# Token-major residual in the last layers of a one-core transformer kernel

**Trace summary.** One profiled execution on the slowest core, in us unless ns is written; L12 is line 12 of the kernel. 1 busy time (PEld: TensorE's weight loads), 2 busy tenths in 40 slices (PEclk: granted clock), 3 DMA queues, 4 the chain that ended last, 5 costly groups with the idle time before them and its releaser, 6 DMA issues.

```text
span 2572.8 us, 38064 instructions
## 1 busy us (share of the span) xinstructions
PE 2430.2 (94%) x15566; PEld 1772.3 (69%) x15566; DVE 1079.0 (42%) x1567; ACT 673.6 (26%) x829; POOL 42.2 (2%) x34
## 2 busy tenths in 40 slices
PE   7999899999999999999989899779999799998998
PEld 5667644444444444444449899779988799998998
DVE  7773311111111111111137565666564455575653
ACT  2121300000000000000034443444343443434442
POOL 0000000000000000000000000000000000000000
PEclk9999899999999999999999999989999899999999
DMA  8464389999999999999964355335443144543451
GB/s 355 146 233 183 141 356 421 422 422 422 422 422 422 422 422 422 422 422 422 422 291 164 142 185 187 132 111 180 181 147 146 66 173 185 182 148 131 181 182 78
DMA packets 93763, 676.41 MB, mean 263 GB/s; under 512 B 10452, under 2 KB 11096, under 8 KB 11640
## 3 DMA queue, kind: packets, MB, share of 16 engines
q1 hardware_dynamic: 92592, 673.36, 65.8%
q10 hardware_dynamic: 1096, 1.97, 0.2%
HBM read 674.23 MB, written 1.06 MB: 262 GB/s over the span
## 4 chain that ended last, share of the span: by engine, by line
PE 77%; DMA 13%; DVE 6%; ACT 2%; issue 1%; SPq 0%; POOL 0%; DVEq 0%; ACTq 0%; POOLq 0%
PE psum L765 13%; PE psum L457 13%; PE psum L458 13%; PE psum L459 13%; DMA ring<-in_w_exp 13%; PE psum L790 6%; PE psum L749 3%; PE psum L532 2%; PE psum L633 2%; PE psum L471 2%; DVE arena L1442 2%; PE psum L800 1%; DVE arena L1436 1%; PE psum L671 1%; DVE arena_parts L1442 1%; DVE x L1436 1%
## 5 line engine op out<-in xcount | busy, mean ns | idle before, releaser
L458 PE MATMUL psum<-arena_parts,ring_parts 128*128 128x256 f32 x2832 | 809.3, 286 | 0.0
L457 PE MATMUL psum<-h_parts,ring_parts 128*128 128x256 f32 x1920 | 555.2, 289 | 39.2 <-DVE arena_parts L1442 37.9
L458 PEld LDWEIGHTS psum<-arena_parts,ring_parts 128*128 128x128 f32 x2832 | 552.5, 195 | 0.2
L368 DVE TENSOR_TENSOR ring_parts<-ring,ring_parts 128x2048 fp32r<-128x2048 f32 x181 | 414.5, 2291 | 324.6 <-ACT ring_parts L1237 320.1
L459 PE MATMUL psum<-h_parts,ring_parts 128*128 128x256 f32 x1920 | 548.0, 285 | 0.0
L765 PE MATMUL psum<-ring,arena 128*64 128x512 f32 x2176 | 487.0, 598 | 5.1 <-DMA ring<-in_w_exp 5.1
L457 PEld LDWEIGHTS psum<-h_parts,ring_parts 128*128 128x128 f32 x1920 | 373.6, 195 | 49.5 <-issue 32.1
L459 PEld LDWEIGHTS psum<-h_parts,ring_parts 128*128 128x128 f32 x1920 | 373.6, 195 | 0.0
L1237 ACT ACTIVATE ring_parts<-ring 128x2048 fp32r<-128x2048 f32 x181 | 342.3, 1904 | 71.2 <-DMA ring<-in_w_mix 46.5
L765 PEld LDWEIGHTS psum<-ring,arena 128*64 128x64 f32 x2176 | 152.2, 137 | 296.8 <-issue 296.8
L1439 DVE TENSOR_SCALAR arena<-psum 128x512 f32<-128x512 f32 x68 | 47.0, 692 | 616.7 <-ACT arena L1216 459.2
(11 more groups left out here) (250 smaller groups left out, 1875.0 us busy)
## 6 DMA issues: line engine op xcount, KB each, us to landing
ring<-in_w_exp SPq DMA_DIRECT2D x408, 1024.0 KB, 18.8
ring<-in_w_ffn SPq DMA_DIRECT2D x132, 1024.0 KB, 4.8
ring<-in_w_mix SPq DMA_DIRECT2D x49, 1024.0 KB, 4.8
ring<-in_w_ada SPq DMA_DIRECT2D x24, 1024.0 KB, 6.3
ring<-in_w_in SPq DMA_DIRECT2D x16, 1024.0 KB, 11.0
ring<-in_w_out SPq DMA_DIRECT2D x4, 1024.0 KB, 4.8
ring<-in_w_attn SPq DMA_DIRECT2D x2, 1024.0 KB, 4.7
ring<-in_w_ssm SPq DMA_DIRECT2D x2, 1024.0 KB, 8.1
```

Source lines behind the costliest of these rows:

```text
L368: return engine.tensor_tensor(ring_parts[:, s, :], ring[:, s, :], ring_parts[:, RAW + s, :], ALU.subtract)
L457: mm(out, w[0], a[0], start=start, stop=False, **more)
L458: mm(out, w[0], a[1], start=False, stop=False, **more)
```

**Starting point.**

| what | value |
|---|---|
| measured time | 2577.06 us |
| profiled execution, its own time and span | 2574.77 us, 2572.8 us |
| PE, DVE, ACT busy | 2430.2, 1079.0, 673.6 us (94%, 42%, 26%) |
| chain that ended last, by engine | PE 77%, DMA 13%, DVE 6%, ACT 2% |
| expert stage, slices 7 to 20 of 40 | DMA engines 90% busy or more, 421 to 422 GB/s |
| three-part products 128x256 (L457, L458, L459) | 286 ns mean of one, pipelined |
| VectorE pass from PSUM, 128x512 (L1436) | 688 ns mean |
| weight split, one piece | ACT 1904 ns (L1237), DVE 2291 ns (L368) |

**Computes.**

```python
for i in range(4):                       # mixers: conv, pool, differential attention, conv
    g = norm_g[i]
    m = mixer(_rms(x, g[0]))             # conv and attention: 1024 -> 3072 ... -> 1024
    x = x + _rms(m, g[1])
    f = (silu(h @ w_gate) * (h @ w_up)) @ w_down     # h = _rms(x, g[2]), inner width 2816
    x = x + _rms(f, g[3])
# _rms(x, g) = x * rsqrt(mean(x*x, over channels) + 1e-6) * g
# pool: for windows 2, 4, 8, 16: (windowed mean over tokens - x) @ w_pool[g], times pool_scale
```

**Patch.** The residual of the last layers is kept token-major: 128 tokens on the partitions, two such tiles, 1024 channels along the free axis. Output products take the activations as the stationary operand and the weights as the moving one: for FFN down 512 columns at a time, for the mixers' outputs 256. The mean square of a token is then a sum along the free axis (`accum_out` of a ScalarE Square). The next input is turned back to channel-major by TensorE transposes; its 1/rms row is spread by a product of ones with a diagonal, after the first piece. Gains along channels are written once to DRAM and read back broadcast. The pool mixer's window means become products with a 256x256 band matrix per window (`win`, 1/rms folded in). In the experts, the gather makes token-major rows, then transposes; the scatter accumulates token-major. GpSimd's additions of squares are gone. The output is turned back and written in four parts.

```diff
             def gather():
-                for m in range(KC):
-                    for t in range(TT):
-                        last = mm(psum[:, 6, m * CAP:(m + 1) * CAP], h_tok[:, t, m * P:(m + 1) * P], sel[:, t, :], ...
+                for t in range(TT):
+                    for half in range(2):
+                        last = mm(psum[side(half), 6, :], sel[:, t, :], h_tok[:, t, half * HALF:(half + 1) * HALF],
...
+            def turn_gathered(b):
+                pe.wait_ge(sem("g_tok_ready"), b + 1)
+                for m in range(4):
+                    last = turn(psum[:, 6, m * P:(m + 1) * P], g_tok[:, m * P:(m + 1) * P], ident)
+                last.then_inc(sem("g_turned"), 1)
...
-            norm_sums(4)
+            def next_input(bank):
...
+                for i, (t, half) in enumerate(REGIONS):
+                    pe.wait_ge(sem("xt_ready"), 4 * k + i + 1)
+                    for c in range(4 * half, 4 * half + 4):
+                        last = turn(halves(bank, 4)[:, place_of(c), tok(t)], x_t[:, t, c * P:(c + 1) * P], ident)
+                    last.then_inc(sem("xt_turned"), 1)
+
+            def spread_rstd(bank):
...
+                for t in range(TT):
+                    last = mm(psum[:, bank, tok(t)], ones, spread_t[:, t, :], start=True, stop=True)
...
+            def pool_input():
+                for g in range(len(POOL_WINDOWS)):
+                    pe.wait_ge(sem("window_ready"), g + 1)
+                    for c in (2 * g, 2 * g + 1):
...
+                        for t in range(TT):
+                            last = mm(psum[:, c % 4, 0:T], x_t[:, t, c * P:(c + 1) * P], win[:, t, g, :],
+                                      start=t == 0, stop=t == TT - 1)
...
+            def out_product(src, ready):
+                for i in range(4):
...
+                    if i == 3:
+                        order = [(k, t) for t in range(TT) for k in range(KC)]
+                    for k, t in order:
...
+                        last = product(out, two(src, k, tok(t)), two(w, slice(k, k + KC + 1, KC)),
+                                       start=i % 2 == 0 and k == 0, stop=k == KC - 1, skip_group_check=True)
...
                 def back(n, i, buf, more=0, begin=False, end=False):
-                    for m in range(KC):
-                        for k in range(2):
-                            last = product(halves(0, 4)[:, m, :], two(w, k * KC + m), two(f_parts, buf, k),
+                    order = [(t, half, k) for k in range(2) for t, half in REGIONS]
+                    if end:
+                        order = [(t, half, k) for t, half in REGIONS for k in range(2)]
+                    for t, half, k in order:
+                        last = product(psum[:, 2 * t + half, :], two(f_parts, buf, k, tok(t)),
+                                       two(w, slice(k * D + half * HALF, k * D + (half + 1) * HALF)),
...
# ScalarE
+            def result_norm(bank):
...
+                for i, (t, half) in enumerate(regions_of(k)):
...
+                    go(unused, src, ACT.Square, accum_out=sum_sq[:, 2 * t + half:2 * t + half + 1]
+                       ).then_inc(sem("result_squared"), 1)
...
+                        step(go(rstd_ln[:, t:t + 1], sum_sq[:, 2 * t + 1:2 * t + 2], ACT.Ln, bias=part_sq[:, t:t + 1],
+                                scale=1.0 / D))
+                        go(rstd_out[:, t:t + 1], rstd_ln[:, t:t + 1], ACT.Exp, scale=-0.5).then_inc(sem("result_rstd"), 1)
...
+            def next_input(scales, bank, spread):
+                x_square(0)
                 for c in range(KC):
+                    act.wait_ge(sem("xt_turned"), 4 * at["turned"] - 1 + c // 4)
...
+                    go(h2[0][:, c, :], halves(bank, 4)[:, place_of(c), :], ACT.Copy, scale=scales[:, c:c + 1]
+                       ).then_inc(sem("late_h_high"), 1)
+                x_square(1)
+                x_rstd()
+                next_gains()
...
# VectorE
+            def add_result(bank):
...
+                    tt(mix[:, t, wide(half)], src, gains[:, (row + 1) % 2, wide(half)], ALU.mult).then_inc(sem("mixed_ready"), 1)
+                    if half == 1:
...
+                        for n in range(2):
+                            stt(x_t[:, t, wide(n)], mix[:, t, wide(n)], rstd_out[:, t:t + 1], x_t[:, t, wide(n)],
+                                ALU.mult, ALU.add).then_inc(sem("xt_ready"), 1)
+            def next_input(scales, bank):
+                for c in range(KC):
+                    dve.wait_ge(sem("late_h_high"), at["h"] + c + 1)
+                    stt(h2[1][:, c, :], halves(bank, 4)[:, place_of(c), :], scales[:, c:c + 1], h2[0][:, c, :], ALU.mult, ALU.subtract
+                        ).then_inc(sem("late_h_low"), 1)
...
```

More of the change, by code:

```diff
@@ L91, in window_scales @@
     t = np.arange(T)
-    counts = [np.minimum(t + w - 1 - w // 2, T - 1) - np.maximum(t - w // 2, 0) + 1 for w in POOL_WINDOWS]
-    return np.tile(np.concatenate([1.0 / c for c in counts]), (P, 1)).astype(np.float32)
+    out = np.zeros((TT, P, len(POOL_WINDOWS), T), np.float32)
+    for g, w in enumerate(POOL_WINDOWS):
+        lo, hi = np.maximum(t - w // 2, 0), np.minimum(t + w - 1 - w // 2, T - 1)
+        inside = (t[:, None] >= lo[None, :]) & (t[:, None] <= hi[None, :])
+        mean = np.where(inside, 1.0 / (hi - lo + 1), 0.0) - np.eye(T)
+        out[:, :, g, :] = mean.reshape(TT, P, T)
+    return np.ascontiguousarray(out.transpose(1, 0, 2, 3).reshape(P, -1)).astype(np.float32)
 def t5_bucket(rel):
@@ L191, with result_signals, regions_of, gain_block @@
 MIXER_H, FFN_H = (0, 0, 3, 5), (1, 2, 4, 6)
+REGIONS = ((0, 0), (0, 1), (1, 0), (1, 1))
+BY_HALF = ((0, 0), (1, 0), (0, 1), (1, 1))
+RESULTS = 2 * LAYERS + 1
+def result_signals():
+    table, n = [[("out_done", i + 1) for i in range(4)]], 4
+    for layer in range(LAYERS):
+        first, end = LAYER_AT[layer], LAYER_AT[layer] + MIXER_PIECES[layer]
+        if layer == POOL_LAYER:
+            table.append([("out_done", n + i + 1) for i in range(3)] + [("late_pieces_read", end)])
+            n += 3
+        else:
+            table.append([("out_done", n + 1), ("late_pieces_read", end - 2), ("out_done", n + 2), ("late_pieces_read", end)])
+            n += 2
+        table.append([("out_done", n + i + 1) for i in range(3)] + [("late_pieces_read", end + FFN_PIECES)])
+        n += 3
+    return table
+RESULT_DONE = result_signals()
+assert len(RESULT_DONE) == RESULTS
+def regions_of(k):
+    return BY_HALF if k % 2 else REGIONS
+POOL_RESULT = 2 * POOL_LAYER + 1
+GAIN_ROW = [k + (k > POOL_RESULT) for k in range(RESULTS)]
+GAIN_ROW[POOL_RESULT] += 1
+POOL_ROW = POOL_RESULT
+def gain_block(row):
+    if row == 0:
+        return 4 * LAYERS + 1
+    if row == POOL_ROW:
+        return 4 * LAYERS
+    k = GAIN_ROW.index(row)
+    return 4 * ((k - 1) // 2) + (1 if k % 2 else 3)
 def late_fills(n):
@@ L359, in build @@
         full = [sem(f"weights_in{s}") for s in range(SLOTS)]
-        late_full = [sem(f"late_weights_in{s}") for s in range(SLOTS)]
+        late_full = [sem(f"late_weights_in{s}") for s in range(RAW)]
         pieces = sem("pieces_read")
@@ L370, in build, with wide, tok, place_of @@
         late = sem("late_pieces_read")
+        def wide(half):
+            return slice(HALF * half, HALF * half + HALF)
+        def tok(t):
+            return slice(P * t, P * t + P)
+        def place_of(c):
+            return 4 * (c // 4) + 2 * (c % 2) + (c % 4) // 2
         def side(half):
@@ L704, in _, with turn_x @@
             norm_sums(7)
+            def turn_x(t):
+                pe.wait_ge(sem("x_ready"), KC)
+                for k in range(KC):
+                    last = turn(psum[:, k // 4, (k % 4) * P:(k % 4 + 1) * P], x[:, k, tok(t)], ident)
+                last.then_inc(sem("tokens_turned"), 1)
+            turn_x(0)
             for k in range(KC):
@@ L723, in _ @@
                           start=True, stop=True)
[L724 removed]
+            last.then_inc(sem("router_done"), 1)
             for k in range(4, KC):
@@ L728, in _ @@
                 last = turn_h(1, k)
-            last.then_inc(sem("h_turned"), 1)
+            last.then_inc(sem("tokens_turned"), 1)
+            pe.wait_ge(sem("tokens_ready"), 2)
+            turn_x(1)
             pe.wait_ge(sem("mask_ready"), 1)
@@ L797, in scatter, with last_scatter @@
                 pe.wait_ge(sem("y_tok_ready"), b)
[L798 removed]
+                for t in range(TT):
                     for half in range(2):
[L800 to L801 removed]
+                        last = mm(psum[:, 2 * t + half, :], sel_t[side(half), tok(t)], y_tok[side(half), :],
+                                  start=False, stop=False, skip_group_check=True)
                 last.then_inc(sem("scatter_done"), 1)
[L804 removed]
+            def last_scatter(b):
+                pe.wait_ge(sem("y_tok_ready"), b)
+                for t, half in REGIONS:
+                    mm(psum[:, 2 * t + half, :], sel_t[side(half), tok(t)], y_tok[side(half), :],
```

(154 more changed lines are left out.)

279 lines of the change are left out of this document (146 added, 133 removed).

**Predicted.** The prediction took TensorE to bound the last layers, with time lost only where a result is normalised and added. Its terms summed to 98 us, of which it kept 95: likeliest 2482 us, range 2462 to 2510.

**After the run.** New time over old: 0.9646, so faster.

The changed kernel takes 2486.14 us (median of 4 runs, 2485.02 to 2489.58) against 2577.56 us of the kernel before in the same runs: a ratio of 0.9646, 95% interval 0.9632 to 0.966, 91 us less. The profiled execution took 2489.58 us, the slowest of the four, with a span of 2487.8 us, 85.0 us under that of before. The forecast was 2482 us.

The account below looks back on a forecast made before the run.

Parts of the forecast that it names:

- Some 8.5 us saved at each of seven places: Last layers, where a result is normalised and added: a shorter token-major chain saves about 8.5 us at each, 59 in all.
- The estimate of the chain behind the last matmul, 4 us: Behind a result's last matmul: Square, gain pass, add, four transposes, one copy and one subtraction, estimated at 4 us.
- The pool stage from 39.4 to about 20 us, 19 saved: Pool stage between two sums: band products (some 7 us), one piece and the chain need about 20 us, 19 saved.
- 7 us at the end: End of the span: last sums start 14.6 us before it; transposes and a split store need 7 to 8, 7 saved.
- 13 us from 512-column down products: FFN down products: 24 matmuls of 512 columns for 48 of 256, 5.44 us a piece for 5.74, 44 pieces, 13 us.
- The experts are held by their transfers, and the cheaper gather shortens only their tail: Experts: transfers at 422 GB/s hold them, so the cheaper gather only shortens their tail; no size given.
- It would end slower if the longer serial part on ScalarE starved TensorE: After each place, squares and copies ahead of weight splits starve TensorE by some 14 us: about 2595 us; slower 0.03.
- The priced terms, 98 us: Whole kernel: the places' 59, the pool's 19, the end's 7 and the down products' 13 us sum to 98 us.
- 3 us had been kept back: Whole kernel: of the 98 us sum the prediction kept 95.

**Why the prediction was right, and which terms were not.**

The main cause of the 91 us is that the places where a result is normalised and added to the residual became shorter (the eight of the last layers and the one after the experts, with the pool's window means): they give 63.7 of the 85.0 us between the spans of the two profiled executions. At the five places behind a mixer or FFN result, which gave 35.3 us, more than half of that comes from normalising a result while TensorE still makes the rest of it. With the squares held back until the whole result was there, and nothing else changed, the kernel took 2520.3 us for 2486.1: 34 us more (28.4 between the spans), the largest part that a run isolates. The wait from a mixer result's last matmul to the first FFN product grew from 4.2 us to 8.8 us, more than the 7.7 us of the old kernel, and the waits at the five places by 20.0 us together. The other parts are read from the traces and no run takes them away alone: the first piece behind such a place is fed at TensorE's pace (6.0 us for 10.5), and in the pool stage band products of 8.9 us stand where 18.9 us went by without a matmul.

- *Some 8.5 us saved at each of seven places (after the experts, three mixers, the pool and two FFNs), 59 us.* This term was mis-sized: the seven gave 38.1 us. The estimate of the chain behind the last matmul, 4 us, was near at the three mixer results (4.2, 4.2 and 4.7 us) and short at two FFN results (5.0 and 4.9), and the five gave 6.1 to 8.0 us each. The step that failed was to price the other two places alike. After the experts 9.1 us of weight splits and a table load on ScalarE still stand in front, and all four regions (128 tokens by 512 channels each) come at once, so nothing overlaps: 4.5 us. After the pool the place became 1.7 us longer: the extra scale pass makes VectorE and ScalarE take turns, 2.16 us a region, and the piece behind it took 7.8 us, 4 us of them at a granted clock of 0.50 (1.2 GHz). With the four scale passes issued in a row the wait fell from 12.0 to 8.4 us.
- *The pool stage from 39.4 to about 20 us, 19 saved.* Measured 20.9 us, 18.4 saved. The band products took 8.9 us where 7 were assumed, 2.8 us of them at a granted clock of 0.50.
- *7 us at the end.* Measured 7.2.
- *13 us from 512-column down products.* The four FFN bodies (from a layer's first piece to its last) gave 13.2 us; with 256 columns again the kernel took 2498.5 us, 12.3 us more. The pitch seen on the attention's value products carried over unchanged, 228 ns. The Trainium skill, page "TensorE: Matmul & The Clock Gate", section "Wait — 56ns, not 53.3ns?", gives back-to-back matmuls at the full clock N divided by 2.4 GHz plus about 2.5 ns. By that page of the Trainium skill, as an estimate, joining two of 256 columns would save 2.5 ns, 2.6 us over 1056 pairs; these traces show 119.6 and 228 ns and five times that gain, so the measurement decides.
- *The experts are held by their transfers, and the cheaper gather shortens only their tail.* Right from 400 us on, where both kernels move 422 GB/s, and wrong before: with the old gather put back the kernel took 2495.2 us, 9 us more, and the experts 1007.2 us for 999.9. The tail is 1.6 of these 7.3 us; most of the rest is in their first 82 us, which moved 349 GB/s for 378. The step overlooked that transfers into the ring start only as TensorE frees its slots, so a slower TensorE delays them: from 345 to 360 us it did 52 matmuls for 70, at a granted clock of 0.77 for 1.00, the queue waited up to 12.0 us for a slot (3.0 with the new gather), and the transfers moved 279 GB/s for 420.
- *It would end slower if the longer serial part on ScalarE starved TensorE.* It did not: inside the FFN TensorE shows no idle time in the windows, 711 matmuls in 100 us, a fifth of them wide.

That the time came so near the forecast is in part luck. The priced terms, 98 us, gave 76.9 in the spans: the seven places fell 21 us short. Two gains without a price made up 8 of these, about 5 us in the experts and 3.0 us in the mixers, and 3 us had been kept back. The medians then differ by 91 us and not by 85, as the profiled execution of the changed kernel was its slowest of four and that of the kernel before (2574.77 us) lay under its median.

**What to carry to other kernels.**

A layout that lets a reduction finish region by region gains by the order in which the producer finishes its regions: after the first conv result, 5.2 of the 8.0 us saved were lost again when the consumer waited for all regions. Check that the last piece completes them one after another, and that the consumer waits for each and not for all. Price each place where stages meet by itself: a place without a producer to hide behind gained 4.5 us here where others gained 6 to 8, and one with one more pass between two engines lost 1.7. When two engines hand regions back and forth, issue the passes of the first kind ahead of those that wait; that took 3.6 us off the wait after the pool.

**What the hardware showed that was not expected.**

- Joining two matmuls of 256 columns to one of 512 saves 12 ns of 239 in a stream where each has a weight load of its own (119.6 ns against 227 to 228 ns).
- A Square with an accumulated sum is two ScalarE instructions. In the timeline of ScalarE, kernel after:

```profile
1437.27 0.60 ACT L1443 ACTIVATE ada_sum<-psum 128x512 f32<-128x512 f32 x1 [1.56 <-PE psum L535]
1437.77 0.19 ACT L1443 ACTIVATION_READ_ACCUMULATOR ada_sum<-psum 128x1 f32 x1
```

- In the two kernels with the narrow gather, the granted clock was 0.50 and 0.56 (1.2 GHz for all or most of the time) from 345 to 350 us, a few us after the second expert's gather; in the changed kernel and in the one with squares from the whole result, both with the wide gather, it was 1.00 (2.4 GHz) in that stretch. TensorE was busy without a break in all four from 325 to 400 us, so no idle time came before this fall. Around the first expert's gather the clock was low in all four for a while (0.50 over 10 us with the narrow one, 0.73 and 0.70 over 5 us with the wide one), but there TensorE had idle time. Windows of the kernel before and of the one after:

```profile
345.00:350.00 5.00, 5.00 (x12) 1.32 (x14) 1.41 (x5) 0.00 (x0) 0.00 (x0) 0.50 0.32 100
```

```profile
345.00:350.00 5.00, 5.00 (x25) 1.60 (x21) 0.00 (x0) 0.04 (x1) 0.00 (x0) 1.00 1.01 419
```

In the kernel before, half the matmuls of the changed one were done in those 5 us, and the transfers fell to 100 GB/s with them.
